# Tile 1's activations fetched two at a time, and two more buffers for the high halves of a chunk

### Which function is being tuned?

```python
def block(xb):                      # 128 tokens
    q = (xb @ w_pq).reshape(128, 8, 2, 128)
    ...
    vs, ci = lax.top_k(cand, 16)    # 16 experts of each of 8 heads, for each token
    ...
    u = peer_u[expert]
    act = jax.nn.gelu(jnp.einsum('thkd,td->thk', u, xb))
    return jnp.einsum('thk,thkd->td', gates * act, peer_v[expert])
...
h = layer_norm(ALPHA * h + peer(h, ...), ln2_g, ln2_b)
```

### What was edited?

`second_tile` on GpSimd issued one activation behind each of the sixteen rows of a head; now it issues two behind each of the first eight and none behind the others. A chunk's fifth and sixth high halves (`e` of 4 and 5) used the first two of four buffers again; now, from chunk 1 on, they lie in `mid`, which held the products of the stage before until they were stored. The waits of `high_v` follow: each buffer is then used once in a chunk.

```diff
--- before.py
+++ after.py
@@ -160,6 +160,7 @@
         rows = sb("rows", [P, 2, D])
         work_at = place()
         work = sb("work", [P, 10 * BANK])
+        mid_at = place()
         mid = sb("mid", [P, 4 * BANK])
         ident = sb("ident", [P, P])
         iota = sb("iota", [P, K])
@@ -209,6 +210,11 @@
         v_low = [lo4[:, n, :, :] for n in range(NW)] + [
             nc.alloc_sbuf_tensor_at("lo_work", [P, 2, HALF], F32R, offset=work_at)[:, :, :],
             nc.alloc_sbuf_tensor_at("lo_big", [P, 2, HALF], F32R, offset=big_at + 4 * 6 * D)[:, :, :]]
+        hi_mid = nc.alloc_sbuf_tensor_at("hi_mid", [P, 2, HALF], F32R, offset=mid_at)
+
+        def v_high(c, e):
+
+            return hi_mid[:, e - 4, :] if e >= 4 and c >= 1 else hi4[:, e % 4, :]
         acc0 = rows[:, 0, :]
         p_stage_1, p_stage_23 = mid[:, 0:4 * P], mid[:, 4 * P:12 * P]
 
@@ -639,10 +645,15 @@
 
             def high_v(c, e):
                 u, half = 4 * c + e // 2, e % 2
-                act.wait_ge(halves_done, H_V + 8 * c + e - (7 if e in (2, 3) else 3))
+                if c == 0 or (c == 1 and e < 2):
+                    act.wait_ge(halves_done, H_V + 8 * c + e - (7 if e in (2, 3) else 3))
+                elif c == 1 and e == 4:
+                    act.wait_ge(p_stored, 32 * CHUNKS)
+                elif c >= 2 or e < 4:
+                    act.wait_ge(halves_done, H_V + 8 * c + e - 7)
                 if half == 0:
                     act.wait_ge(v_landed[u % V_PLACES], v_landed_by(u))
-                act.activation(hi4[:, e % 4, :], v_raw[u % V_PLACES][:, half * HALF:(half + 1) * HALF], ACT.Copy
+                act.activation(v_high(c, e), v_raw[u % V_PLACES][:, half * HALF:(half + 1) * HALF], ACT.Copy
                                ).then_inc(hi_done, 1)
 
             def v_slots(h, first=False, last=False, choosing=True):
@@ -776,7 +787,9 @@
                     if not last:
                         if j == 0:
                             pool.wait_ge(staged_p, h + 2)
-                        value(j)
+                        if j < 8:
+                            value(2 * j)
+                            value(2 * j + 1)
 
             with pool.Fori(0, HEADS - 1) as h:
                 second_tile(h)
@@ -1271,7 +1284,7 @@
                 u, half = 4 * c + e // 2, e % 2
                 dve.wait_ge(hi_done, split_count(CHUNKS + c, e) + 1)
                 dve.tensor_tensor(v_low[u % V_PLACES][:, half, :], v_raw[u % V_PLACES][:, half * HALF:(half + 1) * HALF],
-                                  hi4[:, e % 4, :].bitcast(F32), ALU.subtract).then_inc(halves_split, 1)
+                                  v_high(c, e).bitcast(F32), ALU.subtract).then_inc(halves_split, 1)
 
             def v_slots(h, first=False, last=False, choosing=True):
                 for k in range(24 if last else 32):
@@ -1581,7 +1594,7 @@
                             pe.wait_ge(v_landed[(4 * c + m) % V_PLACES], v_landed_by(4 * c + m))
                         raw, low = v_raw[(4 * c + m) % V_PLACES], v_low[(4 * c + m) % V_PLACES]
                         for part in range(2):
-                            vh = hi4[:, (2 * m + half) % 4, part * COLS:(part + 1) * COLS]
+                            vh = v_high(c, (2 * m + half) % 6)[:, part * COLS:(part + 1) * COLS]
                             vl = low[:, half, part * COLS:(part + 1) * COLS]
                             for t in range(2):
                                 at = 2 * P * m + P * t
```

### What does the profiler show before the change?

One profiled execution on the slowest core, in us unless ns is written; L12 is line 12 of the kernel. 1 busy time (PEld: TensorE's weight loads), 2 busy tenths in 40 slices (PEclk: granted clock), 3 DMA queues, 4 the chain that ended last, 5 costly groups with the idle time before them and its releaser, 6 DMA issues.

```text
span 3012.9 us, 34909 instructions
## 1 busy us (share of the span) xinstructions
PE 2876.7 (95%) x12704; PEld 2308.5 (77%) x12704; DVE 2117.4 (70%) x3009; ACT 717.4 (24%) x1016; POOL 1716.2 (57%) x1029
## 2 busy tenths in 40 slices
PE   7999999999899999999999999999998999999996
PEld 6887777778767888888888888888865766676664
DVE  6006754530368788888888888888668987788778
ACT  1003320010122233222223222223232322232221
POOL 5666654546314376888888888888244333333331
PEclk9999999999999999999999999999999999999998
DMA  5222273242249999999999999999999999999995
GB/s 218 85 97 100 92 248 129 74 165 96 70 146 375 359 352 326 350 354 342 331 337 344 356 349 340 346 344 340 368 344 369 400 375 376 381 396 369 386 396 218
DMA packets 199733, 861.70 MB, mean 286 GB/s; under 512 B 56785, under 2 KB 86609, under 8 KB 106705
## 3 DMA queue, kind: packets, MB, share of 16 engines
q0 software_dynamic: 96256, 402.90, 36.5%
q1 hardware_dynamic: 64368, 400.58, 35.0%
q10 hardware_dynamic: 39008, 57.03, 5.2%
HBM read 809.97 MB, written 50.46 MB: 286 GB/s over the span
## 4 chain that ended last, share of the span: by engine, by line
PE 46%; POOL 18%; issue 13%; DVE 10%; DVEq 5%; DMA 4%; ACTq 2%; ACT 1%; POOLq 0%; SPq 0%
POOL gate_d L717 11%; PE psum L1592 4%; PE psum L1365 3%; PE psum L1367 3%; PE psum L1366 3%; POOL ring L697 3%; PE psum L1345 3%; PE psum L1346 3%; PE psum L1347 3%; PE psum L1594 3%; PE psum L1595 3%; PE psum L1596 3%; DMA work<-products,work 2%; DVE vg L1164 2%; PE psum L1550 2%
## 5 line engine op out<-in xcount | busy, mean ns | idle before, releaser
L717 POOL DMA_INDIRECT gate_d<-work x256 | 547.8, 2140 | 79.6 <-issue 77.7
L1557 PE MATMUL psum<-src_high,hi 128*128 128x384 f32 x1536 | 526.1, 343 | 17.0 <-DVE lo L1008 16.9
L1559 PE MATMUL psum<-src_high,lo 128*128 128x384 f32 x1536 | 514.5, 335 | 0.0
L1558 PE MATMUL psum<-src_low,hi 128*128 128x384 f32 x1536 | 514.4, 335 | 0.0
L545 ACT ACTIVATE hi<-ring 128x1024 fp32r<-128x1024 f32 x230 | 229.8, 1024 | 832.3 <-PE psum L1559 506.6
L697 POOL DMA_INDIRECT ring<-peer_v,work x128 | 177.1, 1383 | 316.3 <-DVE vg L1164 240.9
L1594 PE MATMUL psum<-hi,ab_high 128*128 128x512 f32 x768 | 319.4, 416 | 38.9 <-DVE lo L1273 29.2
L1550 PE MATMUL psum<-big,ring 128*128 128x384 f32 x1024 | 335.4, 486 | 0.0
L684 POOL TENSOR_TENSOR w_low<-ring,w_high 128x1024 fp32r<-128x1024 f32 x128 | 316.1, 2470 | 18.8 <-issue 0.2
L682 POOL TENSOR_SCALAR w_high<-ring 128x1024 fp32r<-128x1024 f32 x128 | 138.0, 1078 | 324.6 <-PE psum L1347 170.3
L1008 DVE TENSOR_TENSOR lo<-ring,hi 128x1024 fp32r<-128x1024 f32 x230 | 272.9, 1189 | 53.9 <-ACT hi L545 40.4
(11 more groups left out here) (265 smaller groups left out, 5316.5 us busy)
## 6 DMA issues: line engine op xcount, KB each, us to landing
ring<-u_units SPq DMA_DIRECT2D x128, 1024.0 KB, 7.0
ring<-peer_v SPq DMA_DIRECT2D x86, 1024.0 KB, 9.2
ring<-w_units SPq DMA_DIRECT2D x79, 1024.0 KB, 4.8
work<-peer_v SPq DMA_DIRECT2D x21, 1024.0 KB, 9.4
big<-peer_v SPq DMA_DIRECT2D x21, 1024.0 KB, 9.5
gate_d<-big ACTq DMA_DIRECT2D x16, 1024.0 KB, 14.2
products<-mid ACTq DMA_DIRECT2D x32, 512.0 KB
big<-gate_d SPq DMA_DIRECT2D x24, 512.0 KB, 9.3
```

Source lines behind the costliest of these rows:

```text
L717: pool.indirect_dma_start(gate_d, bass.IndirectOffsetOnAxis(st_s[side][:, j:j + 1], 0), val_s[side][:, j:j + 1], None, compute_op=ALU.add) ...
L1557: pe.matmul(dst, wh, src_high[:, kt, P:SEQ], start=(kt == 0), stop=False)
L1558: pe.matmul(dst, wh, src_low[:, kt, P:SEQ], start=False, stop=False)
L1559: mm = pe.matmul(dst, wl, src_high[:, kt, P:SEQ], start=False, stop=False)
```

### How long did it take before?

| quantity | value |
|---|---|
| median of 3 executions | 3012.17 us (3008.55 to 3015.23) |
| the profiled execution: time, span | 3014.72 us, 3012.9 us |
| busy over the span: TensorE, VectorE, GpSimd, ScalarE | 2876.7, 2117.4, 1716.2, 717.4 us |
| granted TensorE clock, mean | 0.984 |
| this stage: first and last `L1594` matmul start | 2189.4 and 2979.7 us |
| this stage, 791 us: TensorE, VectorE, GpSimd busy | 753.64, 648.38, 284.06 us |

### Faster or slower?

The edit saved 1.5% of the run time.

The changed kernel takes 2966.7 us (median of 4 executions, 2964.29 to 2969.84), against 3013.07 us for the kernel before on the same chip: a ratio of 0.9847, 95% interval 0.9833 to 0.9861. That is 46.4 us less, where 30 were forecast.

A forecast was written before the change was run, and what follows sets the result against it. The prediction took TensorE's pace, held back by the transfers, to bound the last large stage: 3 to 5.5 us saved in each of seven heads, 23 to 38 in all, taken as 30, so 2982 us, range 2965 to 3002.

The forecast's parts named there:

- The cause: Last large stage: VectorE's 66.1 us wait in 7 times for the sixteenth activation starts TensorE's gap; should go nearly whole.
- The ceiling: Last large stage: about 7.4 us lost per head, seven heads beginning with a gap, at most 52 us to regain.
- The clock: Last large stage: TensorE runs at a lower clock behind each gap, counted within the 7.4 us lost per head.
- The transfers' limit: Last large stage: transfers near their limit at 391 to 400 GB/s keep a head at 95 to 97 us.
- The buffers: Last large stage: two further high buffers let ScalarE run six halves ahead, not four, absorbing what is left of the wait.
- The size of the lead: Last large stage: the sixteenth activation is issued with the eighth row, half a head (some 50 us) ahead.
- The way to the other side: Last large stage: paired activations delay the next rows, 2 us more per head, about 3026 us; chance of slower 0.04.

### Why was the prediction right, and where it was off?

**The cause: right.** The prediction said that VectorE's wait for a head's sixteenth activation starts a gap in TensorE's work once per head. It is the main cause: with the new order of the fetches alone, and four high-half buffers as before, the stage took 751.7 us against 797.4, which is 45.7 of the 47.6 us that the whole change brought, and VectorE's wait fell from 66.1 to 1.8 us. The ceiling, 7.4 us in each of seven heads or 52 us, taken from one head of the chain, held too: 47.6 came. The heads are not alike, though: in the kernel before TensorE was busy for 86.29 us of the 100 from 2289 us, behind the longest wait of VectorE (12.5 us), and for 95 to 97 in the windows behind it.

**The clock: right.** The prediction counted a lower clock behind each gap into those 7.4 us. TensorE's waits for split halves, 29.2 + 7.2 us before and 2.8 + 1.2 us after, give 32.4 of the 47.6 us. The rest is TensorE's own work, which took longer before, as the whole stage shows, before first and then after, in windows (PE, PEld, DVE, ACT and POOL busy with instructions, clock, DMA share, GB/s):

```profile
2189.40:2986.80 797.40, 760.43 (x2816) 536.16 (x2816) 653.50 (x718) 223.30 (x236) 284.06 (x252) 0.98 0.95 375
```

```profile
2190.10:2939.90 749.80, 745.71 (x2815) 530.57 (x2816) 651.74 (x718) 218.62 (x236) 334.50 (x252) 1.00 0.99 400
```

The same matmuls kept TensorE busy for 760.43 - 745.71 = 14.7 us more. It goes with the granted clock: 0.98 over the stage before, that is, a part of it at the lower of the two levels (1.2 and 2.4 GHz) after TensorE had stood still, and 1.00 after.

**The transfers' limit: the step that failed.** The prediction let a head take 95 to 97 us because the transfers were "near their limit" at 391 to 400 GB/s, and so took 30 us where its ceiling was 52. The limit was mis-sized: the kernel after moves 413 GB/s with TensorE full, and with the third product left out, when TensorE asks for more than the transfers can bring, they gave 414 to 417. At 413 GB/s a head takes TensorE's 92.8 us. The error was to read a share of 0.99 of the DMA engines' time as their limit. The share counts the time that packets took; at 391 GB/s it was 0.99, at 413 it is 1.02. The trace of the kernel before already had a stretch that moved more, 20 us just before a gap with TensorE full (same columns):

```profile
2489.00:2509.00 20.00, 20.00 (x78) 14.48 (x77) 15.32 (x12) 5.45 (x6) 7.61 (x8) 1.00 1.01 411
```

The transfers were indeed near a limit, but it lay at or just above TensorE's pace, and so took nothing back. The Trainium skill, page "DMA: Bandwidth & Descriptors", section "Bandwidth", gives a core about 358 GB/s when both cores of a memory domain stream, and has 425 GB/s measured with 16 MB and one core at work; here, with one core at work, the traces show up to 417 GB/s, above the first and near the second.

**The buffers: over-rated.** The prediction let the two further high-half buffers absorb what was left. With the buffers and the old order of the fetches the kernel took 3006.06 us against 3014.61, and the stage 786.6 us against 797.4, and VectorE's wait even grew from 66.1 to 94.7 us. On top of the new order of the fetches they brought 751.7 - 749.8 = 1.9 us, one trace against one, which is too little to be called shown.

**The size of the lead: more than was needed.** The prediction named the lead of half a head. With the last activation issued only two rows earlier, none in pairs behind the later rows, and four high-half buffers, the kernel took 2970.16 us (ratio 0.9864, 0.9826 to 0.9902), the same as with two activations behind each of a head's first eight rows and four buffers (2975.54 us, 0.9864).

**The way to the other side: didn't come.** The prediction feared that two activations behind a row would delay the next rows in the same queue. They did not hold back the rows: VectorE's waits for rows of tile 1 were 1.3 us twice in the whole stage. GpSimd, which the prediction left at 34 of 100 us, was busy for 42, as its gather of an activation took 1410 ns in the mean in place of 1074, but it had the room.

### What carries over to other kernels?

A small fetch that gates the next round should not be queued behind the buffer which the last step of this round frees: its landing time is then added to the work of the engine that waits for it in every round, and where that engine has less room than this, the kernel pays. Two more buffers further down took back only 10.8 us of the stage here, an earlier fetch 45.7. Issue it earlier by its landing time (here 10.4 us, two rows); more lead brought nothing more here. A share of busy time of the transfers near 1 isn't yet their limit: take the rate from a run that asks for more.

### What did the runs show of the hardware?

- The transfers of one core reached 414 to 417 GB/s over windows of 100 us, with rows gathered by GpSimd and plain 1 MB loads side by side.
- The landing time of a 1 MB load is no measure of the rate alone: 20.4 us (median) where the transfers held TensorE back at 414 to 417 GB/s, 13.7 at 413 GB/s with six high-half buffers, but 9.3 at 409 GB/s with four of them and the last activation two rows earlier, and 9.2 in the kernel before.
- A gather of one 4-byte number for each of 128 partitions took 9.1 us to land in the median of the kernel before, and 10.37 us in its chain, with row gathers ahead of it in its queue.
- The start of this stage moved between 2182.5 and 2195.8 us in kernels whose work ahead of it is the same; one part of a change is better compared by the length of its stage than by the time.
